# Start, first weight unit, last weight unit and loop exit of a one-core hybrid decoder layer

### What does this kernel compute?

```python
h = rmsnorm(x, attn_norm_g[l], NORM_EPS)
proj = h @ w_in[l]                         # (256, 1024) @ (1024, 5632)
u, q_swa, k_swa, v_swa, q_mem, gate_logits = jnp.split(proj, offs, axis=-1)
...
x = x + merged @ w_out[l]
x = x + moe_ffn(rmsnorm(x, ffn_norm_g[l], NORM_EPS), w_router[l], b_router[l], w_mlp1[l], ...)

def moe_ffn(h, w_router, b_router, w1, b1, w2, b2):
    logits = (t @ w_router + b_router).astype(f32)
    top_vals, top_idx = lax.top_k(logits, TOP_K)
    ...
    for e in range(N_EXPERTS):
        hid = t @ w1[e] + b1[e]            # w1[e]: 1024 x 2048, 8 MB
        x_glu = jnp.minimum(hid[:, ::2], SWIGLU_LIMIT)
        x_lin = jnp.clip(hid[:, 1::2], -SWIGLU_LIMIT, SWIGLU_LIMIT)
        act = x_glu * jax.nn.sigmoid(SWIGLU_ALPHA * x_glu) * (x_lin + 1.0)
        y = act @ w2[e] + b2[e]            # w2[e]: 1024 x 1024, 4 MB
        out = out + comb[:, e:e + 1] * y.astype(f32)
```

### What was edited?

1. PE runs 16 filler transposes first and then x's transposes as soon as x's tile has landed; the transposes of the norm gains come after the first tile's, and take in only the first norm's gains (one DMA instead of three). The other two gain vectors go with the other parameters (90 rows instead of 74), whose transposition moves behind the second k of the first products. DVE's copy of ldt moves behind its first bank emptying. ACT makes a copy early, into a place that is written again later.
2. Around the routing, PE takes the second tile's logits before the first tile's gather, and six fillers go.
3. The first load that waits for a buffer (unit 11) is made in two halves of 1 MB, the first issued when PE is through with the first half of unit 0. The last unit is loaded in two halves, too, with a semaphore for its second half.
4. Each engine reads `count` earlier, in a place where it waits for something else, and one branch stands around the loop of all further passes.

```diff
@@ sync
+            sp.wait_ge(first_half_used, 1)
+            feed_half(UNITS, 0)
+            sp.wait_ge(used, 1)
+            feed_half(UNITS, 1)
+            for u in range(UNITS + 1, TOTAL_UNITS):
...
-                if u % UNITS == UNITS - 1:
+                if u % UNITS == UNITS - 1 or u == TOTAL_UNITS - 1:
                     feed_half(u, 0)
                     feed_half(u, 1)
...
-            store_outputs(0)
             sp.wait_ge(count_ready, 1)
             most = sp.value_load(count[0:1, 0:1], min_val=0, max_val=SEQ)
-            with sp.Fori(1, PASSES) as p:
-                with sp.If(most > p * SLOTS):
+            store_outputs(0)
+            with sp.If(most > SLOTS):
+                with sp.Fori(1, PASSES) as p:
+                    with sp.If(most > p * SLOTS):
@@ scalar
+            act.wait_ge(pool_step, 1)
+            nc.scalar.copy(gT_all[:, 8:24], half[:, :])
             wait_emptied(act, "gparam")
...
+            nc.scalar.copy(gT_all[:, 8:24], bank("param")[:, 74:90])
@@ tensor
-            keep_clock(bank("xT00"), 8)
-            pe.wait_ge(gprm_in, 3 * 16)
-            transposes("gparam", [gprm[:, :]])
-            keep_clock(bank("xT00"), 6)
+            keep_clock(bank("xT00"), 16)
             for t in range(TT):
                 pe.wait_ge(x_in[t], 16)
                 for h in range(2):
                     transposes(f"xT{t}{h}", [xres[:, t, P * k:P * k + P] for k in range(4 * h, 4 * h + 4)])
-            pe.wait_ge(prm_in, 5 * 16)
-            pe.wait_ge(ldt_ready, 1)
-            transposes("param", [prm[:, :]])
+                if t == 0:
+                    pe.wait_ge(gprm_in, 16)
+                    transposes("gparam", [gprm[:, :]])
...
+                    if k == 1:
+                        pe.wait_ge(prm_in, 7 * 16)
+                        pe.wait_ge(ldt_ready, 1)
+                        transposes("param", [prm[:, :]])
...
-            first_gather(0, 0, TB)
+            logits(1, range(4), ("hT10",))
             residual_transposes("hT11", 1, (4, 5))
             residual_transposes("hT12", 1, (6, 7))
-            logits(1, range(4), ("hT10",))
             logits(1, range(4, KD), ("hT11", "hT12"))
+            first_gather(0, 0, TB)
+            second_places()
             first_gather(0, 1, YB)
-            second_places()
-            keep_clock(bank("hT10"), 6)
...
+                    if (expert, k) == (0, 0):
+                        ins.then_inc(first_half_used, 1)
...
+                    if (expert, r) == (EXPERTS - 1, KD - 2):
+                        pe.wait_ge(last_landed, 16)
...
+                        if i == EXPERTS // 4:
+                            pe.wait_ge(count_ready, 1)
+                            most = pe.value_load(count[0:1, 0:1], min_val=0, max_val=SEQ)
...
-            moe(0, True)
-            pe.wait_ge(count_ready, 1)
-            most = pe.value_load(count[0:1, 0:1], min_val=0, max_val=SEQ)
-            with pe.Fori(1, PASSES) as p:
-                with pe.If(most > p * SLOTS):
+            most = moe(0, True)
+            with pe.If(most > SLOTS):
+                with pe.Fori(1, PASSES) as p:
+                    with pe.If(most > p * SLOTS):
```

More of the change, by code:

```diff
@@ L181, in hybrid_layer @@
         roots = at(80, TT, P)
-        gprm = at(60, P)[0:24, :]
+        gprm = at(60, P)[0:8, :]
         uT = at(70, 8, 4, NCHUNK)
@@ L249, in hybrid_layer @@
         gT_all = sb("gT_all", [P, 24])
-        prm = early(74, P)
+        prm = early(90, P)
         ldt_raw = early(48, 2)
@@ L320, in hybrid_layer @@
         landed = [sem(f"landed{s}") for s in range(UNITS)]
+        last_landed = sem("last_landed")
+        first_half_used = sem("first_half_used")
         used = sem("used")
@@ L457, in feed_half @@
                              weights(m, e, u - FIRST_UNIT[m, e])[:, 2048 * i:2048 * i + 2048])\
-                    .then_inc(landed[u % UNITS], 16)
+                    .then_inc(last_landed if (u, i) == (TOTAL_UNITS - 1, 1) else landed[u % UNITS], 16)
             def feed(u):
                 m, e = [f for f in FEED if FIRST_UNIT[f] <= u][-1]
-                if u % UNITS == UNITS - 1:
+                if u % UNITS == UNITS - 1 or u == TOTAL_UNITS - 1:
                     feed_half(u, 0)
@@ L496, in _ @@
             feed_half(UNITS - 1, 1)
-            for u in range(UNITS, TOTAL_UNITS):
+            sp.wait_ge(first_half_used, 1)
[3 more added lines that the diff above has]
+            for u in range(UNITS + 1, TOTAL_UNITS):
                 m, e = [f for f in FEED if FIRST_UNIT[f] <= u - UNITS][-1]
@@ new lines, in _, with first_again, second_again @@
+            store_outputs(0)
+            with sp.If(most > SLOTS):
+                with sp.Fori(1, PASSES) as p:
+                    with sp.If(most > p * SLOTS):
+                        sp.wait_ge(y_full, p * EXPERTS)
+                        before = (p - 1) * EXPERTS
+                        def first_again(e, wait=True):
+                            for j in range(W1_UNITS):
+                                if wait:
+                                    sp.wait_ge(w1_again_used, (before + e) * W1_UNITS + (j + 1 - W1_UNITS))
+                                sp.dma_start(units[j], w1v[e, j]).then_inc(again[j], 16)
+                        def second_again(e, wait=True):
+                            for j in range(W2_UNITS):
+                                if wait and j == 0:
+                                    sp.wait_ge(w2_again_used, before + e)
+                                elif wait:
+                                    sp.wait_ge(y_full, p * EXPERTS + e)
+                                sp.dma_start(units[W1_UNITS + j], w2v[e, j]).then_inc(again[W1_UNITS + j], 16)
+                        first_again(0, wait=False)
+                        first_again(1)
+                        second_again(0, wait=False)
+                        with sp.Fori(1, EXPERTS - 1) as e:
+                            first_again(e + 1)
+                            second_again(e)
+                        second_again(EXPERTS - 1)
+                        store_outputs(p)
+                        sp.wait_ge(out_done, (p + 1) * (16 * 2 * TT))
+                        sp.sem_inc(again_stored, 1)
@@ L663, in row @@
                 return v.unsqueeze(0)
-            act.dma_start(gprm[0:8, :], attn_norm_g.rearrange("(k p) -> k p", p=P)).then_inc(gprm_in, 16)
-            act.dma_start(gprm[8:16, :], mem_norm_g.rearrange("(k p) -> k p", p=P)).then_inc(gprm_in, 16)
-            act.dma_start(gprm[16:24, :], ffn_norm_g.rearrange("(k p) -> k p", p=P)).then_inc(gprm_in, 16)
+            act.dma_start(gprm[:, :], attn_norm_g.rearrange("(k p) -> k p", p=P)).then_inc(gprm_in, 16)
             act.dma_start(ldt_raw[32:48, :], ssm_log_dt.rearrange("(q h) -> q h", h=2)).then_inc(ldt_in, 16)
@@ L697, in _ @@
             act.dma_start(prm[73:74, :], row(mem_k_gain)).then_inc(prm_in, 16)
+            act.dma_start(prm[74:82, :], mem_norm_g.rearrange("(k p) -> k p", p=P)).then_inc(prm_in, 16)
+            act.dma_start(prm[82:90, :], ffn_norm_g.rearrange("(k p) -> k p", p=P)).then_inc(prm_in, 16)
+            act.wait_ge(pool_step, 1)
+            nc.scalar.copy(gT_all[:, 8:24], half[:, :])
             wait_emptied(act, "gparam")
@@ L930, in moe @@
                 pair(p * 16 + 15, last=True)
+                most = None
+                if first_pass:
+                    act.wait_ge(count_ready, 1)
+                    most = act.value_load(count[0:1, 0:1], min_val=0, max_val=SEQ)
                 empty_y(p * EXPERTS, EXPERTS - 1, H0)
-            moe(0, True)
[L934 to L938, removed]
+                return most
+            most = moe(0, True)
+            with act.If(most > SLOTS):
+                with act.Fori(1, PASSES) as p:
+                    with act.If(most > p * SLOTS):
+                        moe(p, False)
         @block.tensor
@@ L1323, in arrived @@
                 u = FIRST_UNIT[m, e] + j
-                pe.wait_ge(landed[u % UNITS], (32 if u % UNITS == UNITS - 1 else 16) * (u // UNITS + 1))
+                pe.wait_ge(landed[u % UNITS], 32 * (u // UNITS + 1) if u % UNITS == UNITS - 1 else
+                           16 * (u // UNITS + 1 + (u % UNITS == 0 and u >= UNITS)))
                 return halves[u % UNITS]
@@ L1481, in moe @@
                 scatter(eg0, 1, EXPERTS - 1, final=True)
-            moe(0, True)
-            pe.wait_ge(count_ready, 1)
-            most = pe.value_load(count[0:1, 0:1], min_val=0, max_val=SEQ)
-            with pe.Fori(1, PASSES) as p:
-                with pe.If(most > p * SLOTS):
-                    pe.wait_ge(out_ready, 2 * TT * p)
-                    moe(p, False)
+                return most
+            most = moe(0, True)
+            with pe.If(most > SLOTS):
+                with pe.Fori(1, PASSES) as p:
+                    with pe.If(most > p * SLOTS):
+                        pe.wait_ge(out_ready, 2 * TT * p)
```

(23 more changed lines are left out.)

### What does the profiler show before the change?

How to read it: one execution, slowest core, us unless ns; L and a number is a source line. 1 busy time by engine, 2 the same in 40 slices (tenths; PEclk the granted TensorE clock), 3 DMA queues, 4 the chain that set the end, 5 groups by cost and what they waited for, 6 DMA issues and landing times.

```text
span 1266.7 us, 16540 instructions
## 1 busy us (share of the span) xinstructions
PE 1229.3 (97%) x7043; PEld 577.6 (46%) x7043; DVE 294.0 (23%) x693; ACT 206.9 (16%) x420; POOL 92.2 (7%) x189
## 2 busy tenths in 40 slices
PE   8999999999999999999999999999999999899997
PEld 5447887888533334343333434333333323242422
DVE  4876226404221021010112101011211101010101
ACT  2214537600211001010100101001010101010100
POOL 1294800000200000000000000000000000000000
PEclk9999999999999999999999999999999999999999
DMA  9832518266899999999999999999999999999994
GB/s 297 271 133 80 159 24 306 96 266 234 345 373 425 428 426 426 427 425 429 426 427 427 427 426 426 426 428 427 426 427 427 427 427 425 427 426 427 429 425 203
DMA packets 65616, 453.15 MB, mean 358 GB/s; under 512 B 15607, under 2 KB 17737, under 8 KB 38793
## 3 DMA queue, kind: packets, MB, share of 16 engines
q1 hardware_dynamic: 65360, 452.05, 87.1%
q10 hardware_dynamic: 184, 0.04, 0.0%
HBM read 448.79 MB, written 1.05 MB: 355 GB/s over the span
## 4 chain that ended last, share of the span: by engine, by line
PE 72%; DMA 23%; SPq 2%; DVE 1%; ACT 1%; POOL 1%; issue 0%; ACTq 0%; DVEq 0%; POOLq 0%
PE ps L1343 27%; DMA arena<-in_w_mlp 22%; PE ps L1382 11%; PE ps L1138 10%; PE ps L979 7%; PE ps L1317 4%; PE ps L1398 4%; PE ps L1221 2%; PE ps L1367 2%; PE ps L1355 2%; SPq L429 1%; PE ps L1007 1%; PE ps L964 1%; PE ps L1428 1%; PE ps L1125 0%
## 5 line engine op out<-in xcount | busy, mean ns | idle before, releaser
L1343 PE MATMUL ps<-arena 128*64 128x512 f32 x2048 | 467.8, 598 | 17.5 <-DMA arena<-in_w_mlp 16.1
L1343 PEld LDWEIGHTS ps<-arena 128*64 128x64 f32 x2048 | 138.3, 136 | 289.8 <-issue 264.6
L1382 PE MATMUL ps<-arena 128*64 128x512 f32 x1024 | 232.1, 598 | 5.5 <-DMA arena<-in_w_mlp 5.4
L1909 DVE TENSOR_SCALAR arena<-ps 128x512 f32<-128x512 f32 x32 | 22.1, 692 | 748.2 <-PE ps L1355 748.2
L1138 PE MATMUL ps<-arena 128*128 128x256 f32 x704 | 155.4, 380 | 0.7 <-ACT arena L775 0.6
L1138 PEld LDWEIGHTS ps<-arena 128*128 128x128 f32 x704 | 132.6, 190 | 21.3 <-issue 3.8
L1382 PEld LDWEIGHTS ps<-arena 128*64 128x64 f32 x1024 | 69.0, 136 | 154.2 <-issue 139.9
L979 PE MATMUL ps<-arena 128*128 128x512 f32 x192 | 82.9, 592 | 0.0
L1317 PEld LDWEIGHTS ps<-arena 128*128 128x128 f32 x480 | 55.8, 191 | 24.3 <-issue 24.3
L1398 PE MATMUL ps<-sq,arena 64*128 64x512 f32 x256 | 63.6, 615 | 0.7 <-ACT sq L886 0.7
L1317 PE MATMUL ps<-arena 128*128 128x128 f32 x480 | 61.5, 281 | 0.0
(11 more groups left out here) (191 smaller groups left out, 694.1 us busy)
## 6 DMA issues: line engine op xcount, KB each, us to landing
arena<-in_w_mlp SPq DMA_DIRECT2D x175, 2048.0 KB, 37.0
arena<-in_w_mlp SPq DMA_DIRECT2D x34, 1024.0 KB, 37.3
arena<-in_w_in SPq DMA_DIRECT2D x10, 2048.0 KB, 8.4
arena<-in_w_mem_kv SPq DMA_DIRECT2D x2, 2048.0 KB, 11.4
arena<-in_w_br_swa SPq DMA_DIRECT2D x2, 2048.0 KB, 12.6
arena<-in_w_out SPq DMA_DIRECT2D x2, 2048.0 KB, 8.7
arena<-in_w_in SPq DMA_DIRECT2D x4, 512.0 KB, 8.0
arena<-in_w_br_ssm SPq DMA_DIRECT2D x1, 2048.0 KB, 7.6
```

The costliest lines, as they stand in the source:

```text
L1343: ins = mm(ps[SLOTS * h:SLOTS * h + SLOTS, H0 + n, :], hgT[:, k, SLOTS * par:SLOTS * par + SLOTS], w[:, 512 * q:512 * q + 512], start=(k = ...
L1382: ins = mm(ps[SLOTS * o:SLOTS * o + SLOTS, b, :], src[:, r, :], w[:, 512 * o:512 * o + 512], start=(r == 0), stop=(r == KD - 1), skip_grou ...
L1909: V.tensor_scalar(hid_g, h[:, :, :, 0], LIMIT, None, ALU.min).then_inc(glu_in, 1)
```

### How fast was the old version?

| | before |
|---|---|
| time, median of 3 (lowest, highest) | 1268.4 us (1268.28, 1268.71) |
| profiled execution: its own time / span | 1268.42 us / 1266.7 us |
| PE busy, share of the span | 1229.3 us, 97% |
| chain that ended last, by engine | PE 72%, DMA 23% |
| DMA on w_mlp, share of that chain | 22% |
| idle PE time before L1343, ended by a DMA of w_mlp | 16.1 us |
| idle PE time before L1382, ended by a DMA of w_mlp | 5.4 us |
| PE idle just before the second tile's gather (349.34 us) | 0.42 us, ended by DVE L1848 |
| last counted instruction (DVE L1962) begins, lasts | 1261.02 us, 0.68 us |
| store of the output: 4 DMAs, median issue to landing | 3.0 us |

### What happened to the run time?

The edit hardly moved the run time (-0.15%).

| | before | changed |
|---|---|---|
| first comparison, 20 executions each: median (lowest, highest) | 1267.73 us (1266.86, 1268.84) | 1266.01 us (1264.43, 1267.64) |
| ratio, with 95% interval | | 0.9985 (0.9978 to 0.9991) |
| repeated beside the last experiment, 21 and 11 executions | 1267.73 us | 1265.25 us (1264.29, 1266.11) |
| ratio, with 95% interval | | 0.998 (0.9971 to 0.9989) |
| profiled execution: its own time / span | 1268.42 / 1266.7 us | 1267.38 / 1265.7 us |

The change makes the kernel 0.15% faster, by the repeat 0.2%: 1.7 to 2.5 us, where 4.6 us were forecast.

The account below looks back on a forecast made before the run. The weight stream was taken to set the end, starting on PE's events. Gains of 1.4 + 0.4 + 1.3 + 0.7 + 0.8 = 4.6 us gave 1263.8 us, range 1261.4 to 1266.3 us.

Parts of the forecast that it names:

- a case that had been given 0.16: Whole kernel: the changed time stays within 0.2% of the kernel before; chance 0.16.
- the start: Before the experts: sixteen fillers end at about 5.7 us, x's transposes follow without a gap; 1.4 us handed on.
- the routing: Before the experts: logits ahead of the gather shorten the way to the second tile's choice by some 0.4 us.
- unit 11 in halves: First expert: first half asked for 1.8 us sooner, part lost in a gap before unit 12; 1.3 us gained.
- the last unit in halves: Kernel's end: first half lands well before the second, but a scatter remains, so only 0.71 us idle goes.
- the exit: After the last addition: count reads and branch passes lie partly behind the stores' 3.0 us; 0.8 us gained.
- the last gap of the stream: Weight stream at 350 to 355 us, DMA busy 0.52, because unit 11 is asked for at 354.99 us.
- The feared other side: Start and experts: late x or parameters, costly count read; start loses 2 us, about 1271 us; slower given 0.04.

Follow-up runs that it names:

- the last experiment: The kernel before with only unit 11 loaded in two halves, first half asked for early; 1268.16 us median, ratio 1.0004 to the kernel before.

### Why was the prediction half right?

The direction held; the size did not. The predicted time was 1263.8 us, with a range of 1261.4 to 1266.3 us, and the measured 1266.01 us lies inside by 0.3 us. That is partly luck: the forecast started from 1268.4 us, the median of three executions, and twenty of them have 1267.73 us. Counted from there, the forecast gain of 4.6 us would be 1263.1 us. A gain of over 0.2% had a chance of 0.80; the first comparison shows 0.15% (0.09 to 0.22), a case that had been given 0.16, and the repeat shows 0.2%.

Five terms made up the forecast gain: the start 1.4, the routing 0.4, unit 11 in halves 1.3, the last unit in halves 0.7, the exit 0.8 us. The kernel gained 1.7 us in the first comparison (median 1267.73 to 1266.01 us) and 2.5 us in the second (1267.73 to 1265.25 us).

**The main cause of the shortfall: unit 11 in halves gave nothing, and cost about 1 us.** Unit 11 is the first load of weights that waits for a buffer. The forecast took it that a first half asked for 1.8 us earlier moves the whole stream up by 1.3 us. The measure of this step is the time from the start of the first expert's products to the end of PE's last wait before the last unit, in the timelines of eight profiled executions. Beside it stands what the loads had moved more (MB) than in the kernel before, at equal times after the first expert's start, summed over the trace's DMA packets, and the time between the first and the last landing share of unit 190, from the semaphore events:

```
                                                             MB more than before at   unit 190,
unit 11 in one piece                us      from    to       +7     +42    +50 us     spread us
kernel before                       891.17  351.30  1242.47                           8.11
changed, unit 11 whole              891.23  348.30  1239.53  -0.02  -0.03  -0.03      8.10
changed, unit 11 whole and
  old routing                       891.34  348.38  1239.72  -0.05  -0.05  -0.05      8.29
unit 11 in halves
changed                             892.66  349.57  1242.23   0.64   0.10  -0.03     10.13
changed, repeated                   892.32  347.49  1239.81   0.73   0.36  -0.12      9.62
changed, old routing                891.86  348.00  1239.86   0.63   0.24  -0.15      9.43
changed, gaps filled                892.80  348.09  1240.89   0.66   0.42  -0.09     10.36
kernel before with the halves alone 892.03  350.26  1242.29   0.65   0.26  -0.12      9.23
```

(Old routing: the first tile's gather ahead of the second tile's logits, with six filler transposes at the end, as before the change. Gaps filled: the new order, with four fillers in each of PE's two idle gaps.) In one piece it is 891.2 us on average, in halves 892.3 us: 1.1 us longer where 1.3 us shorter were forecast, and the two groups don't overlap. The medians agree with the rest of the change in place: with unit 11 whole again the changed kernel took 1264.31 us (1266.01 and 1265.25 us in halves), with the old routing as well 1264.18 us (1265.09 us in halves). The halves alone, put into the kernel before, gave 1268.16 against 1267.73 us (ratio 1.0004, 0.9995 to 1.0013): the forecast gain of 1.3 us is outside the interval, but a cost isn't clear of noise there. From the first expert's start to the final additions the profile with the halves alone is as long as that of the kernel before (907.97 and 907.91 us), since in it the last unit landed 4.9 us behind unit 190 and not 6.4 us.

The step that failed is the one that took the gap before unit 11 for the last gap of the stream. The first half does bring a lead, 0.63 to 0.73 MB or 1.5 to 1.7 us at 427 GB/s after 7 us. Between 7 and 14 us a part of it goes, and after 42 us 0.10 to 0.42 MB are left. The rest goes at the next place where a load waits for PE: in all eight executions unit 19 is asked for 41.7 us after the first expert's start, 6.7 us after unit 18, while a unit takes 4.9 us in the steady stream. Kernels without a lead have enough under way to fill this time; those with a lead have already moved it. From 43 to 48 us after the start the three with a whole unit 11 move 423 to 433 GB/s, the changed kernel 406 GB/s, and the four others with halves 328 to 357 GB/s. After 50 us no lead is left, and none comes back before the end.

What turns no gain into a loss is that a load raises its semaphore in 16 steps, one for each share, and PE goes on at the last. With unit 11 in one piece unit 190's shares land within 8.1 to 8.3 us of each other, in halves within 9.2 to 10.4 us, and by and large the executions with the wider spread are the longer ones. Where this lag comes from is argued, not shown. Packets of 16 KB take 0.61 us and those of 8 KB, which the halves are moved in, 0.31 us; right behind the gap many take longer. Between 350 and 366 us each of the three kernels with a whole unit 11 has 20 to 22 packets that take over 1.3 times that, 0.9 to 1.0 us for an engine on average; the five with halves have 43 to 57 and 1.2 to 1.8 us. But of these five the two with 1.2 us (the changed kernel repeated, and with its gaps filled) are among the three longest, one of them the longest (its clock also fell once among the experts, from 1163.8 to 1167.2 us), and the trace doesn't say which engine moved a packet.

**The start was undersized.** Forecast 1.7 us at the transposes of x and 1.4 us handed on; measured 2.7 us at the products after block u (25.19 to 22.49 us) and 2.99 us at the output products (312.69 to 309.70 us). One execution can mislead here: the last four output products start at 341.41 and 340.38 us in the two profiled executions with the old start and at 337.60 to 338.49 us in the six with the new one, 2.7 us earlier on average. The transposes began 2.2 us earlier (7.42 to 5.22 us), since sixteen fillers took 3.68 us and not twice the 1.97 us of eight. And half of them ran at a better pace, 1.14 us for eight against 1.91 us; the estimate had left the old 3.62 us for sixteen in the sum. With PE busy from the first filler on, the granted clock rose to 2.4 GHz at 7.39 us and no longer at 11.53 us. That the shift is handed on through 300 us of work was right. The terms that failed here are the lengths, not the path.

**The routing gave nothing, and sometimes cost 1.26 us.** Forecast 0.4 us gain from taking the second tile's logits ahead of the first tile's gather. From the start of the last four output products to the first expert it is 9.89 us in the kernel before (341.41 to 351.30 us), and 9.89 us with the new order as well when the clock stays up (337.60 to 347.49 us). The logits end sooner, but the gather behind them was moved into the time that this set free. In the profiled execution of the changed kernel the same stretch took 11.15 us (338.42 to 349.57 us): behind idle times of 0.55 and 0.62 us the granted clock fell to 1.2 GHz at 345 to 349 us, and 24 matmuls took 4.55 us instead of 3.30 us. It fell in one of three profiled executions with these gaps open, and in none of the four with the old order, which has gaps of 0.5 and 0.4 us. In the 31 executions of the changed kernel, the 22 with a mean granted clock of 0.998 or less average 1266.0 us and the 9 with more 1264.8 us; in 48 executions of the kernel before the two groups are alike (1267.8 us). The mean clock also counts the fall at the very end of the program, and the execution of 1264.46 us, which had no fall at the routing, is among the 22; so it is a weak marker, but the difference of 1.2 us fits. The Trainium skill, "TensorE: Matmul & The Clock Gate", Part 1, says that the gate's observation runs free of the kernel's start, so that its turning points vary from run to run. The profiled executions agree: in the six with the new start the first rise comes between 5.36 and 7.64 us, and the fall at the routing in one of three. That the fillers in the gaps prevent it isn't shown: the one execution with them had no fall there, but neither had two without.

**The last unit in halves was right in kind, and worth its 0.7 us in some executions only.** The halves save only what the second one lands later than PE can start. In four of the six profiled executions with the last unit in halves PE began the last 16 products before the second half had landed, by 0.8, 0.8, 0.75 and 0.2 us; in the other two it had landed already. That is 0.4 us on average. In the kernel before PE idled 0.71 us there; in the same kernel with unit 11 alone in halves, and the last unit in one load, it didn't idle at all.

**The exit was oversized, and is not settled.** Forecast 0.8 us for reading the count earlier and one branch around the loop. From the start of the final additions to the end of the span it is 7.49 us before and 7.54 us in the changed kernel's first profile, 6.95 us in its second; over the six profiled executions with the new exit the mean is 7.1 us, over the two with the old one 7.6 us. So 0.5 us, give or take as much. No run took the exit alone.

The sum with measured terms: 2.7 for the start, 0 for the routing, 0.4 for the last unit, 0.5 for the exit, less 1.1 for the halves of unit 11, makes 2.5 us; less another 1.26 us where the clock falls, 1.2 us. The measured 1.7 and 2.5 us lie between these. The kernel with unit 11 in one piece and the old routing has 2.7 + 0.4 + 0.5 = 3.6 us by the same terms and measured 3.6 us (1264.18 against 1267.82 us).

The feared other side, PE waiting for x and a costly read of the count, did not come: x had landed when the fillers ended. And with unit 11 in one piece the experts took the changed kernel 891.23 and 891.34 us, the kernel before 891.17 us, so PE's read of the count in the middle of them costs 0.2 us at most.

### What carries over to other kernels?

Before a load is started sooner, look for the next place where a load waits for the engine that uses it. A lead of the stream lasts only until a load is asked for on that engine's event and the queues have nothing else to do: here 0.7 MB of lead were gone 50 us after the first expert's start. And follow the last share of a load, not the bytes moved: in these kernels the split load left the shares further apart, and the stream ended later.

A stage with idle gaps of half a microsecond on TensorE can have two durations, so profile several executions before its time is put into a sum. The same holds for a wait of 0.7 us at the end of a long stream: it was there in one execution and gone in the next. And work that is moved ahead of a critical result shortens nothing when other work moves into the time behind it: add up the stage from its first to its last event.

### What did the runs show of the hardware that was not expected?

- The 16 shares of a load don't land together even in a long steady stream. In the kernel before, unit 13's shares landed within 2.0 us of each other, unit 190's within 8.1 us (1239.19 to 1247.29 us), while the stream took 4.9 us for each unit. They fall into two groups: of the last unit eight shares had landed by 1244.81 us, the other eight from 1251.70 to 1253.67 us. So during the last microseconds of the stream the DMA engines are only half busy, as a window of the kernel before shows (length, granted clock, DMA share, GB/s):

```profile
1243.00:1248.00 5.00, 1.00 0.57 242
```

- Behind a gap of the stream packets of 16 KB took up to 2.2 us instead of 0.61 us.
- Executions of one kernel differ by about 1 us before the routing is reached: the last four output products start at 337.60 us in one profile of the changed kernel and at 338.42 us in the other, at 340.38 and 341.41 us in the two with the old start. In both pairs the one whose clock rose first is ahead (6.07 against 7.39 us, 10.05 against 11.53 us); that this is the cause isn't shown. A single profile is compared by stretches, not by absolute times.
